# Attention kernel: projection units of the next head reordered and spread anew over the attention steps

## The chip, the cores and the metric

One core of a Trainium2 chip runs the whole kernel as one program. The metric is the device time of one execution in microseconds (us), the median of several runs. All engines (PE, the matrix engine; DVE, the vector engine; ACT, the scalar engine; POOL; and SP, which issues the DMAs) run their own instruction lists in order and meet through semaphores.

## What is computed

One layer of a streaming encoder over 1088 tokens (1024 prompt tokens, 64 sample tokens with 256 cached ones). The part that matters here is the latent attention with 8 heads; retention, gates, output products and the feed-forward part come after it.

```python
def mla_decompress(ckv, w_ukv):
    B, T, _ = ckv.shape
    kv = (ckv @ w_ukv).reshape(B, T, MLA_HEADS, NOPE_DIM + V_DIM)
    return kv[..., :NOPE_DIM], kv[..., NOPE_DIM:]
...
    q = (rms_norm(cq, q_norm_w) @ w_uq).reshape(B, S, MLA_HEADS, NOPE_DIM + ROPE_DIM)
    q = jnp.concatenate([q[..., :NOPE_DIM], rope(q[..., NOPE_DIM:], pos)], axis=-1)
...
    s = (jnp.einsum('bqhd,bkhd->bhqk', q[..., :NOPE_DIM], k_nope).astype(jnp.float32)
         + jnp.einsum('bqhr,bkr->bhqk', q[..., NOPE_DIM:], kpe).astype(jnp.float32)) * scale
    s = jnp.where(mask, s, jnp.finfo(jnp.float32).min)
    p = jax.nn.softmax(s, axis=-1)
    return jnp.einsum('bhqk,bkhe->bqhe', p.astype(v.dtype), v)
```

## The kernel before

Attention runs head by head (lines 98 to 140, `attention_steps`), and every engine goes through the same list of steps. A head has nine query tiles, in the order 8 (the sample tokens), 0, 1, ... 7. For each tile of head h there are four steps. **S** is the scores: PE writes them to PSUM (lines 1380 to 1403), DVE takes the maximum (2538 to 2541), ACT exponentiates (1908). **P**: DVE scales the probabilities by the reciprocal of the row sum (2546, 2547). **T**: PE transposes the probabilities (1414), ACT copies the high part (1923), DVE subtracts to the low part. **O** is the output product for a pair of tiles (1418 to 1436), which ACT copies out (1936). O34 below means head 3, product 4 (the sample tokens); O30 head 3, pair 0. Likewise S33 is head 3, tile 3. All operands are split in a high and a low part in the fp32r format; a low part is a subtraction on DVE (`low`, 2308 to 2310) that reads the same PSUM bank as ACT's copy of the high part.

Between these steps stand fill units (**F**), the projections of the next head, so that PE has work while DVE and ACT do the softmax: K0 to K2 (keys, fp32 products, line 1316, three column groups), V0 to V2 (values, 1322), Q0 to Q2 (queries), and for every second head R0 to R2 (the rotary parts of the queries of a pair of heads). K, Q and V units are copied by ACT (1796 to 1807) and then lowered by DVE. A unit R is not copied: DVE multiplies it with cosine and sine straight from PSUM (`rotate`, 2322 to 2328: one product and four quarter products with swapped rows), POOL adds the two (3067), and in the next step (**D**, `rotary_parts`) ACT copies the sum and DVE makes its low part. K0 also triggers the split of the next weight item (1811, 2454), and SP loads weights at K0 and R0 (844 to 846).

`counts` says how many fill units follow each of the nine tiles of a head. Per tile k the order is: P of the next tile, T of this one, O if a pair is complete, D, S of the tile after next, then `counts[k]` units. An odd head fills for an even one and has twelve units with R; an even head fills for an odd one and has nine.

Units and O products alternate between two PSUM banks (`unit_bank`, 561 to 563). A unit waits for the release of everything up to the unit two places before it in their common order:

```python
        def unit_free(u):

            return u - 1 if u >= 12 else max(0, u - 4)
```

`all_free` then waits until the entries 0 to u - 2 of that order have left PSUM (`p_free` for units, `o_free` for O products; 548 to 552 and 1310). For O products the same wait stands in line 1425. K, Q and V release their bank with DVE's low part, R with the end of `rotate`, O with ACT's copy. At the end of head 6, SP reloads the activations from memory for the retention projections, from the step of unit Q2 of head 7 (858 to 876).

Of the kernel before, what the change touches and what calls it, by code (L numbers as in the profile page):

```python
# [97 lines left out]
def attention_steps(head):  # L98

    order = [(h, tile) for h in (head, head + 1) if h < MH for tile in (8, 0, 1, 2, 3, 4, 5, 6, 7)]
    if head + 1 == MH:

        fill = [("R", 0, *unit) for unit in RET_UNITS]
        counts = (0, 0, 0, 1, 2, 3, 3, 3, 3)
    elif head % 2:
        fill = [("M", head + 1, *unit) for unit in (("K", 0), ("Q", 0), ("R", 0), ("K", 1), ("R", 1), ("Q", 1), ("Q", 2),  # L110
                                                    ("R", 2), ("K", 2), ("V", 0), ("V", 1), ("V", 2))]
        counts = (2, 0, 2, 2, 1, 2, 0, 2, 1)
    else:
        fill = [("M", head + 1, kind, g) for kind in "KQV" for g in range(NG)]
        counts = (0, 2, 0, 2, 0, 2, 0, 2, 1) if head else (0, 1, 0, 2, 0, 2, 0, 1, 1)
    steps = []
    if head == 0:
        steps = [("F", "M", 0, "V", g) for g in range(NG)] + [("S", 0, 8), ("S", 0, 0), ("P", 0, 8)]
        steps += [("F", *fill.pop(0)) for _ in range(2)]
    rotated = []  # L120
    for k, count in enumerate(counts):
        tile = order[k][1]
        if k + 1 < len(order):
            steps.append(("P", *order[k + 1]))
        steps.append(("T", head, tile))

        if k == 0 and head:
            steps.append(("O", head - 1, 3))
        elif k == 1 or k and tile % 2 == 0:
            steps.append(("O", head, 4 if k == 1 else tile // 2 - 1))  # L130
        steps += [("D", *unit) for unit in rotated]
        rotated = []
        if k + 2 < len(order):
            steps.append(("S", *order[k + 2]))
        for _ in range(count):
            what, h, kind, g = fill.pop(0)
            steps.append(("F", what, h, kind, g))
            if kind == "R":
                rotated.append((h, g))
    return steps + ([("O", head, 3)] if head + 1 == MH else [])  # L140
# [42 lines left out]
def build(nc, a, o):  # L183

    with ExitStack() as ctx:
# [343 lines left out]
        for h in range(MH):  # L529
            for s in attention_steps(h):  # L530
                if s[0] == "F":
                    p_order[s[1:]] = len(p_order)
                if s[0] == "O":
                    p_order["M", s[1], "O", s[2]] = len(p_order)
# [266 lines left out]
        def _(sp):  # L801
# [54 lines left out]
            for h in range(MH):  # L856
                for k, s in enumerate(attention_steps(h)):
                    if s == ("F", "M", MH - 1, "Q", NG - 1):

                        sp.wait_ge(p_done, p_order["M", MH - 1, "Q", NG - 1] + 1)  # L860
                        for t in range(KT):
                            sp.dma_start(xn_hi[:, t, :].bitcast(F32), xn_spill[:, 0, t, :]).then_inc(x_in[t], 16)
                    if s == ("F", "M", MH - 1, "V", 1):

                        sp.wait_ge(s_done, 9 * (MH - 1))
                        sp.wait_ge(kv_out, 32)
                        for t in range(3, KT):
                            sp.dma_start(xn_lo[:, t, :].bitcast(F32), xn_spill[:, 1, t, :]).then_inc(x_in[t], 16)
                        sp.wait_ge(p_free, own[p_order["M", MH - 2, "R", NG - 1] + 1])
                        sp.dma_start(cos128[:, :], a["cos128"]).then_inc(tables_in, 16)  # L870
                        sp.dma_start(sin128[:, :], a["sin128"]).then_inc(tables_in, 16)
                    if h == MH - 1 and k == 0:

                        sp.wait_ge(p_done, p_order["M", MH - 1, "V", NG - 1] + 1)
                        for t in range(3):
                            sp.dma_start(xn_lo[:, t, :].bitcast(F32), xn_spill[:, 1, t, :]).then_inc(x_in[t], 16)
                    if s[0] == "F":
                        items_ahead(*s[1:])
                    if s[0] == "O":
                        of_head, pair = s[1:]  # L880
                        n = o_index(of_head, pair)
                        c0, c1 = (SEQ, TOK) if pair == 4 else (pair * 2 * P, (pair + 1) * 2 * P)
                        sp.wait_ge(o_free, n + 1)
                        sp.dma_start(ym_spill[of_head, :, c0:c1], out_f[n % 2][:, 0:c1 - c0]).then_inc(o_out[n % 2], 16)
# [333 lines left out]
        def _(pe):  # L1218
# [153 lines left out]
            pe.wait_ge(var_done, 3)  # L1372
            for head in range(MH):
                for s in attention_steps(head):
                    if s[0] == "F":
                        fill(*s[1:])
# [2001 lines left out]
```

## Time and profile before

| | |
|---|---|
| time, median of 3 runs | 2035.52 us (2034.06 to 2036.26) |
| profiled execution, its own time | 2037.54 us |
| its span | 2035.7 us |
| PE busy | 1967.8 us, 97% |
| DVE busy | 1362.2 us, 67% |
| ACT busy | 831.6 us, 41% |
| POOL busy | 550.8 us, 27% |
| attention, heads 0 to 6 with their fill units | about 130 to 453 us of the span |

The profiled execution is 2.0 us above the median of the runs. The page gives busy time as a share of the whole span, over stages that are limited by different engines. For one stage the timeline of an engine is read: an entry in square brackets is idle time of that engine just ahead of the row, and what released it ("issue" where the profile shows nothing that did).

### The profile page before, as it was taken

To read this page: it belongs to the slowest core of one execution; us is meant where nothing else is said; L and a number is where in the kernel's file an instruction comes from. 1 tells how busy PE (TensorE), PEld (TensorE's weight loads), DVE (VectorE), ACT (ScalarE), POOL (GpSimd) and SP (SyncE) were. 2 spreads that over 40 slices of the span, in tenths; PEclk is the share of its full clock that TensorE was granted. 3 is DMA by queue.
4 is the path that set the end of the run, shared out by engine and by line. 5 is a ranking of instruction groups with operands and counts; after the bars stand their busy time and mean duration, and the time that the engine had idled before them with its cause. 6 is when DMAs were issued, how large, how long until landed. Compare 5 with 4: busy or idle time off the path is not lost.

```text
span 2035.7 us, 35899 instructions
## 1 busy us (share of the span) xinstructions
PE 1967.8 (97%) x14476; PEld 1900.5 (93%) x14476; DVE 1362.2 (67%) x2052; ACT 831.6 (41%) x1426; POOL 550.8 (27%) x438
## 2 busy tenths in 40 slices
PE   8999999999999999899999979999999999999998
PEld 8978888889989998899999979989999999999998
DVE  6567676765566555966668796765665656586676
ACT  6334545442222235455554424543333333343343
POOL 0110000001344443224142223044454444310012
PEclk9999999999999999999999989899999999999999
DMA  8301010142355465755755544123232222383322
GB/s 317 111 27 33 25 33 25 33 183 86 102 176 178 158 228 203 281 190 195 235 192 194 203 147 137 47 82 112 85 113 81 97 107 91 127 343 136 132 95 89
DMA packets 112724, 276.29 MB, mean 136 GB/s; under 512 B 13232, under 2 KB 29552, under 8 KB 106032
## 3 DMA queue, kind: packets, MB, share of 16 engines
q1 hardware_dynamic: 112560, 273.99, 38.4%
q8 instruction: 116, 1.90, 0.4%
q14 instruction: 48, 0.39, 0.1%
HBM read 188.79 MB, written 85.16 MB: 135 GB/s over the span
## 4 chain that ended last, share of the span: by engine, by line
PE 83%; DVE 11%; issue 2%; ACT 2%; DMA 1%; POOL 0%; SPq 0%; DVEq 0%; ACTq 0%; POOLq 0%
PE ps L1221 25%; PE ps L1222 24%; PE ps L1223 24%; PE ps L1316 1%; PE ps L1414 1%; DVE tmp L2317 1%; DVE negmax L2539 1%; PE ps L1322 1%; DVE t_lo L2310 1%; PE ps L1533 1%; DVE pt_lo L2310 1%; PE ps L1514 1%; PE ps L1510 1%; DVE s_lo L2310 1%; PE ps L1511 1%
## 5 line engine op out<-in xcount | busy, mean ns | idle before, releaser
L1221 PE MATMUL ps<-s_hi,t_hi 128*128 128x272 f32 x1344 | 394.1, 293 | 23.7 <-DVE s_lo L2310 21.7
L1222 PE MATMUL ps<-s_hi,t_lo 128*128 128x272 f32 x1344 | 391.8, 292 | 0.0
L1223 PE MATMUL ps<-s_lo,t_hi 128*128 128x272 f32 x1344 | 390.5, 291 | 0.0
L1221 PE MATMUL ps<-sx_hi,t_hi 128*128 128x272 f32 x1232 | 356.7, 289 | 0.5 <-issue 0.5
L1222 PE MATMUL ps<-sx_hi,t_lo 128*128 128x272 f32 x1232 | 356.8, 290 | 0.0
L1221 PEld LDWEIGHTS ps<-s_hi,t_hi 128*128 128x128 f32 x1344 | 257.8, 192 | 27.0 <-DVE s_lo L2310 13.9
L1223 PEld LDWEIGHTS ps<-s_lo,t_hi 128*128 128x128 f32 x1344 | 257.7, 192 | 0.0
L1222 PEld LDWEIGHTS ps<-s_hi,t_lo 128*128 128x128 f32 x1344 | 257.7, 192 | 0.0
L1223 PE MATMUL ps<-sx_lo,t_hi 128*128 128x272 f32 x880 | 255.3, 290 | 0.0
L1221 PEld LDWEIGHTS ps<-sx_hi,t_hi 128*128 128x128 f32 x1232 | 234.7, 191 | 0.7 <-issue 0.6
L1222 PEld LDWEIGHTS ps<-sx_hi,t_lo 128*128 128x128 f32 x1232 | 234.2, 190 | 0.0
L2310 DVE TENSOR_TENSOR t_lo<-t_row,t_hi 128x512 fp32r<-128x512 f32 x190 | 153.3, 808 | 90.8 <-ACT t_hi L1863 82.9
L1863 ACT ACTIVATE t_hi<-t_row 128x512 fp32r<-128x512 f32 x168 | 105.6, 629 | 178.5 <-PE ps L1223 176.1
L1221 PE MATMUL ps<-d_hi,dw_hi 128*128 128x272 f32 x616 | 177.8, 289 | 0.0
L1223 PE MATMUL ps<-d_lo,dw_hi 128*128 128x272 f32 x616 | 177.5, 288 | 0.0
L1222 PE MATMUL ps<-d_hi,dw_lo 128*128 128x272 f32 x616 | 177.2, 288 | 0.0
L1223 PEld LDWEIGHTS ps<-sx_lo,t_hi 128*128 128x128 f32 x880 | 166.9, 190 | 0.0
L2310 DVE TENSOR_TENSOR s_lo<-s_raw,s_hi 128x1088 fp32r<-128x1088 f32 x74 | 114.4, 1547 | 10.0 <-ACT s_hi L1879 9.0
L1908 ACT ACTIVATE p_exp<-ps,negmax,columns 64x320 f32<-64x320 f32 (+8 forms) x72 | 58.1, 807 | 153.9 <-DVE negmax L2540 153.8
L1221 PEld LDWEIGHTS ps<-d_hi,dw_hi 128*128 128x128 f32 x616 | 116.0, 188 | 0.1
L1222 PEld LDWEIGHTS ps<-d_hi,dw_lo 128*128 128x128 f32 x616 | 115.9, 188 | 0.1
L1223 PEld LDWEIGHTS ps<-d_lo,dw_hi 128*128 128x128 f32 x616 | 115.9, 188 | 0.0
(281 smaller groups left out, 4810.2 us busy)
## 6 DMA issues: line engine op xcount, KB each, us to landing
t_row<-in_weights SPq DMA_DIRECT2D x48, 512.0 KB, 5.6
s_raw<-s_x SPq DMA_DIRECT2D x21, 1088.0 KB, 5.6
w_stage<-in_weights SPq DMA_DIRECT2D x35, 512.0 KB, 3.9
s_y<-hg SPq DMA_DIRECT2D x44, 272.0 KB, 2.1
d_raw<-s_y SPq DMA_DIRECT2D x7, 1632.0 KB, 8.2
raw<-in_weights SPq DMA_DIRECT2D x22, 512.0 KB, 4.4
hg<-in_weights SPq DMA_DIRECT2D x22, 512.0 KB, 4.4
d_raw<-s_y SPq DMA_DIRECT2D x7, 1360.0 KB, 6.0
```

What stands on the lines that cost most here:

```text
L1221: nc.tensor.matmul(out, wh, xh, start=start, stop=False, skip_group_check=onto)
L1222: nc.tensor.matmul(out, wl, xh, start=False, stop=False, skip_group_check=onto)
L1223: return nc.tensor.matmul(out, wh, xl, start=False, stop=stop, skip_group_check=onto)
L1316: last = nc.tensor.matmul(ps[:, bank, 0:c1 - c0], w_full[:, slot, k, :], ckn[:, k, c0:c1], start=k == 0, stop=k == 1)
L1322: last = nc.tensor.matmul(ps[0:c1 - c0, bank, (t % 4) * P:(t % 4 + 1) * P], ckn[:, k, c0:c1], w_full[:, slot, 2 + k, :], start=k == 0, sto ...
L1414: last = nc.tensor.transpose(ps[0:w, 4 + t % 2, k * P:k * P + nq], p_exp[n % 2][0:nq, (k0 + k) * P:(k0 + k) * P + w], eye[0:nq, 0:nq])
L1510: nc.tensor.matmul(out, rq[b][:, c0:c1], state[:, :], start=True, stop=False)
L1511: nc.tensor.matmul(out, st_f[n % 2][0:L, 0:L], rv[b][0:L, c, :], start=False, stop=True).then_inc(z_done, 1)
L1514: nc.tensor.matmul(ps[:, 4, 0:DV], kd_f[n % 2][0:L, :], rv[b][0:L, c, :], start=True, stop=True).then_inc(u_done, 1)
L1863: nc.scalar.activation(t_hi[u % 4][:, :, :].rearrange("p k c -> p (k c)"), t_rows[row][:, p, :], ACT.Copy)\
L1908: nc.scalar.activation(p_exp[n % 2][0:nq, 0:nk], src, ACT.Exp, bias=negmax[0:nq, n % 2, 0:1], scale=q_col[0:nq, tile:tile + 1], accum_out= ...
L2310: return nc.vector.tensor_tensor(dst, full, high.bitcast(F32), ALU.subtract)
```

## The change

In `attention_steps`, two lists of counts and one order. In odd heads K1 goes ahead of R0, Q1 ahead of R1, and K2 moves from tile 5's fill (k = 5) to k = 6. In even heads but head 0 the nine units are spread as 1, 1, 1, 2, 0, 2, 0, 1, 1 instead of 0, 2, 0, 2, 0, 2, 0, 2, 1. Heads 0 and 7 are as they were.

```diff
@@ -107,12 +107,12 @@
     elif head % 2:
-        fill = [("M", head + 1, *unit) for unit in (("K", 0), ("Q", 0), ("R", 0), ("K", 1), ("R", 1), ("Q", 1), ("Q", 2),
+        fill = [("M", head + 1, *unit) for unit in (("K", 0), ("Q", 0), ("K", 1), ("R", 0), ("Q", 1), ("R", 1), ("Q", 2),
                                                     ("R", 2), ("K", 2), ("V", 0), ("V", 1), ("V", 2))]
-        counts = (2, 0, 2, 2, 1, 2, 0, 2, 1)
+        counts = (2, 0, 2, 2, 1, 1, 1, 2, 1)
     else:
         fill = [("M", head + 1, kind, g) for kind in "KQV" for g in range(NG)]
-        counts = (0, 2, 0, 2, 0, 2, 0, 2, 1) if head else (0, 1, 0, 2, 0, 2, 0, 1, 1)
+        counts = (1, 1, 1, 2, 0, 2, 0, 1, 1) if head else (0, 1, 0, 2, 0, 2, 0, 1, 1)
```

The order of units and O products in head 3 and head 4, before:

```
3: K0 Q0 O34 R0 K1 O30 R1 Q1 Q2 O31 R2 K2 O32 V0 V1 V2
4: O33 O44 K0 K1 O40 K2 Q0 O41 Q1 Q2 O42 V0 V1 V2
```

and after:

```
3: K0 Q0 O34 K1 R0 O30 Q1 R1 Q2 O31 R2 K2 O32 V0 V1 V2
4: O33 K0 O44 K1 K2 O40 Q0 Q1 O41 Q2 V0 O42 V1 V2
```

## Rows read from the trace of the kernel before

**Rows 1.** The page, busy engines; then windows: us, busy of PE, PEld, DVE, ACT, POOL.
```profile
PE 1967.8 (97%) x14476; PEld 1900.5 (93%) x14476; DVE 1362.2 (67%) x2052; ACT 831.6 (41%) x1426; POOL 550.8 (27%) x438
...
269.65:361.24 91.59, 87.61 (x569) 77.58 (x568) 66.01 (x160) 43.25 (x107) 4.89 (x8) 1.00 0.10 31
277.50:294.95 17.45, 16.03 (x100) 14.54 (x99) 15.79 (x34) 6.40 (x14) 2.03 (x2) 1.00 0.08 30
```

**Rows 2.** Timeline of PE, head 3: start, length, [idle before]: O30, R1, T34, R2, K2, T35, T36, V0, O33.
```profile
282.37 0.36 PE L1221 MATMUL ps<-pt_hi,v_hi 128*128 128x256 f32 x1 [1.42 <-issue]
...
284.92 0.34 PE L1221 MATMUL ps<-cqn_hi,w_hi 128*128 128x384 f32 x1
...
293.05 0.71 PE L1414 MATMUL ps<-eye,p_exp 128*128 128x128 f32 x5
...
297.05 0.34 PE L1221 MATMUL ps<-cqn_hi,w_hi 128*128 128x320 f32 x1
...
298.85 1.66 PE L1316 MATMUL ps<-ckn,w_full 128*128 128x448 f32 x4
...
300.35 0.82 PE L1414 MATMUL ps<-eye,p_exp 128*128 128x128 f32 x6
...
304.52 0.95 PE L1414 MATMUL ps<-eye,p_exp 128*128 128x128 f32 x7 [1.05 <-DVE pt_lo L2310]
...
308.15 3.84 PE L1322 MATMUL ps<-w_full,ckn 128*128 128x128 f32 x32
...
315.63 0.39 PE L1221 MATMUL ps<-pt_hi,v_hi 128*128 128x256 f32 x1
```

**Rows 3.** Timelines of DVE and ACT around R0 and K1 of head 3.
```profile
279.33 0.21 DVE L2540 TENSOR_SCALAR negmax<-negmax,columns 128x1 f32<-128x1 f32 x1
...
280.02 2.25 DVE L2317 TENSOR_TENSOR tmp<-ps,sin 32x384 f32<-32x384 f32 x4
282.30 0.62 DVE L2310 TENSOR_TENSOR k_lo<-ps,k_hi 128x448 fp32r<-128x448 f32 x1
...
279.57 0.78 ACT L1908 ACTIVATE p_exp<-ps,negmax,columns 128x512 f32<-128x512 f32 x1 [1.84 <-DVE negmax L2540]
...
280.66 0.54 ACT L1796 ACTIVATE k_hi<-ps 128x448 fp32r<-128x448 f32 x1 [0.22 <-PE ps L1316]
```

**Rows 4.** Timeline of DVE: P34, scaling of the probabilities for T34.
```profile
290.93 0.75 DVE L2547 TENSOR_SCALAR p_exp<-p_exp,rowsum 128x640 f32<-128x640 f32 x1
```

**Rows 5.** Timeline of DVE: Q2's low, end of S37's maximum, T37's low, K0's low.
```profile
296.42 0.49 DVE L2310 TENSOR_TENSOR q_lo<-ps,q_hi 128x320 fp32r<-128x320 f32 x1 [1.48 <-ACT q_hi L1807]
...
307.14 0.21 DVE L2540 TENSOR_SCALAR negmax<-negmax,columns 128x1 f32<-128x1 f32 x1
...
314.30 1.27 DVE L2310 TENSOR_TENSOR pt_lo<-ps,pt_hi 128x512 fp32r<-128x512 f32 x2
...
324.78 0.62 DVE L2310 TENSOR_TENSOR k_lo<-ps,k_hi 128x448 fp32r<-128x448 f32 x1 [1.26 <-ACT k_hi L1796]
```

**Rows 6.** Timelines: PE at T18 behind head 0, T40, T42, O43; DVE at T47's low.
```profile
174.01 0.36 PE L1414 MATMUL ps<-eye,p_exp 64*128 64x64 f32 x3 [0.45 <-DVE pt_lo L2310]
...
319.92 0.33 PE L1414 MATMUL ps<-eye,p_exp 128*128 128x128 f32 x1 [0.60 <-DVE p_exp L2547]
...
327.62 0.55 PE L1414 MATMUL ps<-eye,p_exp 128*128 128x128 f32 x3 [0.75 <-DVE p_exp L2547]
...
357.69 0.39 PE L1221 MATMUL ps<-pt_hi,v_hi 128*128 128x256 f32 x1
...
356.26 1.27 DVE L2310 TENSOR_TENSOR pt_lo<-ps,pt_hi 128x512 fp32r<-128x512 f32 x2
```

**Rows 7.** Timeline of PE: the first of three waits for reloaded activations, head 7.
```profile
462.33 0.41 PE L1221 MATMUL ps<-xn_hi,w_hi 128*128 128x384 f32 x1 [0.53 <-DMA xn_lo<-xn_spill]
```

**Rows 8.** PE: the gap ahead of V2 in head 0; windows after it, PEclk the seventh figure.
```profile
127.70 1.84 PE L1322 MATMUL ps<-w_full,ckn 128*128 128x128 f32 x12 [2.22 <-DVE q_lo L2310]
...
129.50:133.00 3.50, 3.44 (x13) 2.79 (x13) 3.33 (x10) 1.86 (x5) 0.00 (x0) 0.56 0.00 0
```

## What I predict and how

> **What bounds the kernel now.** The page first: PE is busy for 97% of the span and DVE for 67% [rows 1], so time can only come out of PE's gaps or go into new ones. The table by stretches, read over one odd and one even head, gives 91.59 us for the pair, of which PE is busy 87.61 and DVE 66.01 [rows 1]: about 4.0 us of PE gap a pair, and three such pairs (heads 1 to 6) are touched. That is the most the change can win, 12 us. PE's timeline names the gaps: 1.42 us ahead of O30 (the output product of head 3, pair 0) and 1.05 us ahead of the transposes T36 [rows 2]; in the even head 0.60 us ahead of T40 and 0.75 us ahead of T42 [rows 6]. The gap at O30 is put down to "issue". The code says what it was: a unit may start only when the unit two places before it in the order of units (O products included) has left PSUM. Two places before O30 is R0, whose four-piece rotation on DVE ends at 280.02 + 2.25 = 282.27 [rows 3], 0.10 us before O30. The change puts K1 there instead.
>
> The same stretch has a second reading. From 277.50 to 294.95 DVE is busy 15.79 of 17.45 us [rows 1], 90%, far above its share of the page. DVE runs its list strictly in order, so whatever is added to its wait there comes out at the next thing PE needs from it. That is P34, the scaling of the probabilities for T34: it ends at 290.93 + 0.75 = 291.68 [rows 4], T34 starts at 293.05 [rows 2]. The slack is 1.37 us.
>
> **Part 1, odd heads, K1 ahead of R0.** No instruction is added or removed, only order. Today DVE ends the scores' maximum at 279.33 + 0.21 = 279.54 and goes straight on to the rotation, because R0 is done on PE; K1's low part follows to 282.30 + 0.62 = 282.92 [rows 3]. The rotation covers K1's road over ACT: exp of S33 (279.57), then K1's copy, ended at 280.66 + 0.54 = 281.20 [rows 3]. Turned round, DVE waits for that copy (PE finishes K1 early, so the copy follows exp's accumulator read, which ends about 280.4: copy to 280.93), low part to 281.55, then the rotation of 2.81 us (279.46 to 282.27) to 284.36. Against 282.92 DVE is 1.44 us later. PE gains 282.37 - 281.65 = 0.72 at O30; the next unit, Q1, now has R0 two places before it and starts at about 284.45 instead of 284.92 [rows 2], 0.47 us early.
>
> **Part 2, Q1 ahead of R1.** The same thing again: Q1's low part now stands ahead of the rotation and waits for exp of S34 and the copy on ACT. From the end of a maximum to the start of such a low part DVE idles 1.48 us in one row and 1.26 in another [rows 5]. I take 1.4, near the two. DVE's lag at P34 is 1.44 + 1.4 = 2.9 us (P34 ends at about 294.6). PE is 0.47 early, the slack was 1.37: T34 starts at about 294.65, 1.6 us late. Of the rotary parts that follow, POOL's sum now begins at the rotation's later end with only P34 and one low part to cover it, which adds some 0.6: DVE's lag becomes 3.5 us.
>
> **Part 3, R2 and K2 apart.** R2 waits for Q2's release, today at 296.42 + 0.49 = 296.91 [rows 5] for a start at 297.05 [rows 2], so there is no slack: R2 starts 3.5 us late, at 300.55. Then come R2 (298.85 - 297.05 = 1.80), T35 and S37 (304.52 - 300.35 less the gap of 1.05, so 3.1) and K2 (300.35 - 298.85 = 1.50): 306.95 [rows 2]. T36 needs the low half of T35, which lags too, and starts at about 307.2, 2.7 us after today's 304.52. K2 as a cover hides the old gap of 1.05, as meant. But K2's low part now stands behind the maximum of S37 on DVE. That maximum ends at 307.14 + 0.21 = 307.35 today [rows 5], about 310.5 after; the exp behind it runs over 1024 columns, against 768 for the wait of 1.48, so I take 1.75 us of waiting, and the low part takes 0.62 as K1's does [rows 3]: K2 is released at 312.9. V0 has K2 two places before it. PE comes to V0 at 307.2 + (308.15 - 304.52) = 310.8 [rows 2] and waits 2.1 us: V0 starts 4.8 us late. The head ends at O33, which today waits for the last low half of T37 (314.30 + 1.27 = 315.57 [rows 5], O33 at 315.63 [rows 2]); DVE's chain behind V1 carries it to about 320.3. Sum for an odd head: **+4.7 us**. Bounds: if DVE's chain were to absorb all, the two gaps go and nothing comes, -2.5; if every lag adds and none overlaps (three waits of 1.75 on top of today, and 0.6 for POOL), +5.9.
>
> **Part 4, even heads.** K0 goes ahead of T40 and fills its gap of 0.60; K2 goes ahead of T42, whose P42 slips a little because K0's copy and the weight split behind it now stand before T40 on ACT: of 0.75 about 0.4 remains. Q0 then has K2 two places before it, and K2's low part is behind the maximum of S43 and exp: 0.4 is lost. From Q0 on PE is 0.8 us ahead. At the head's end one value unit instead of two stands ahead of T47. O43 starts at 357.69, 0.16 us after the last low half (356.26 + 1.27 = 357.53) [rows 6], so DVE's chain ends the head, not PE; worked out in the same way, its maximum of S47 slips by 1.0 because V0's low part now precedes it, and the part saves about that at the end. Head 0 already has these last counts, and PE waits 0.45 us for a low half of T07 there [rows 6]. So what is won in the middle is waited away: **0 us**, between -1.35 (both gaps gone for good) and +0.5.
>
> SP's queue moves along: the weight loads at K0 and R0 are issued behind the same stores, a long time ahead of their use, and cost nothing. In head 6, SP's reload of the activations starts when Q2 of head 7 is done, and PE waits three times at its end, 0.53 us at the first [rows 7]. A wait late in head 6 is taken off these: -0.6 us in all.
>
> **Sum.** 3 x 4.7 + 3 x 0 - 0.6 = +13.5 us. The profiled execution took 2037.54 us (span 2035.7), 2.0 us above the median of 2035.52; the shift is carried over as it is: 2051.0 for such an execution, 2049.0 for the median. Behind head 6 PE's work is unchanged and follows PE.
>
> **Rivals.**
> A, the forecast: DVE's order becomes the bound of the odd heads. 2049, own range 2042 to 2056 (odd heads at 2.3 to 5.9 each, even heads at 0 to +0.5, and on the low side -0.2).
> B, faster: the gap at O30 and the one at T36 go and DVE catches up inside the stretches where it idles (1.48 and 1.26 us in the two rows of [rows 5]). Its place is T34: it decides in this direction if DVE's lag at P34 stays below the slack of 1.37 us, so if a low part put ahead of a rotation costs DVE under 0.7 us each. Price: up to 3 x (1.42 + 1.05) = 7.4 and up to 3 x 1.35 = 4.0 from the even heads, 2035.5 - 9 = 2026 with most of it realised. Against it: the 90% of rows 1 and the idle pattern; for it: copies could start earlier since PE runs K first.
> C, no change: DVE loses as in A up to T34 but later waits overlap, so that the even heads' gains pay for it; 2035.
> D, much slower: the clock. After the gap of 2.22 us ahead of the third value unit of head 0 the granted clock is 0.56 over 129.5 to 133.0 [rows 8], part of it at the lower of the two levels (1.2 GHz), and the gap of 1.42 at O30 did not bring it down (1.00 over 277.50 to 294.95 [rows 1]). A has two gaps of about 1.7 and one of 2.1 in each odd head. If one stretch of 3.5 us such as that of rows 8 falls in each of three to nine places, it costs about 1.6 each: 5 to 14 us more, 2058 taken.
> The Trainium skill, "TensorE: Matmul & The Clock Gate", Part 1, says that "the default state is throttled, and activity releases the throttle". By that rule a PE that waits more pays twice, which is D; the stretch after the long gap agrees with it, and the one after 1.42 us shows that a short gap can go free.
> E: the edit acts only as a renaming of order without effect on any wait. Excluded for practical purposes, since O30's predecessor by two places does change.
>
> **Chances.** A 0.68, D 0.14, B 0.10, C 0.08, E 0. About 0.2% (4 us) is what a measurement of this kernel can tell from no change. One in a hundred of A is counted as no change. Faster 0.10, same 0.09, slower 0.81. The range leaves out B and the ends of D: 2036 to 2062.
>
> **What would show it.** In the changed kernel's odd heads: O30 about 0.7 us earlier after S33 with a smaller gap; K1's and Q1's low parts each with over 1.2 us of idle released by an ACT copy; a PE gap of 1.3 to 2 us ahead of T34 put down to p_exp; one of about 1.7 ahead of R2 and 2 ahead of V0, both with no plain releaser or a DVE low part; none ahead of T36 over 0.5. The pair lasts about 96.3 us. In the even heads the gap ahead of T40 is gone, and the head keeps its length. Wrong if T34 follows Q2 with no gap: then DVE had more slack than I read, and B holds. If the clock shows stretches of half speed in heads 1 to 6, D holds.

## The result, and the profile after

The changed kernel takes 2053.68 us (median of 4 runs, 2053.21 to 2056.19) against 2035.79 us: 17.9 us or 0.9% slower, ratio 1.0092 with a 95% interval of 1.0074 to 1.0109. Its profiled execution took 2056.19 us with a span of 2054.4, 18.7 above the span before. The forecast was 13.5 us slower.

The page of the changed kernel, span and busy engines, hardly shows it: PE is busy for 96% instead of 97%, DVE for 67% as before.

```profile
span 2054.4 us, 35899 instructions
...
PE 1974.2 (96%) x14476; PEld 1904.2 (93%) x14476; DVE 1370.2 (67%) x2052; ACT 830.6 (40%) x1426; POOL 549.3 (27%) x438
```

The table by stretches does (columns as in [rows 1]: length, busy of PE, PEld, DVE, ACT, POOL, granted clock). First the kernel before, from O03 to O63, that is from head 1's first output product to head 7's:

```profile
174.51:449.72 275.21, 262.82 (x1699) 232.77 (x1699) 198.64 (x482) 129.61 (x314) 14.65 (x21) 1.00 0.14 48
```

Then the same six heads after the change, and within head 3 the pair of heads of [rows 1], the two value units V0 and V1, and a stretch of head 5:

```profile
174.90:468.80 293.90, 270.08 (x1699) 237.08 (x1699) 203.95 (x481) 128.86 (x314) 14.74 (x21) 0.98 0.14 46
...
276.83:375.15 98.32, 90.22 (x568) 79.08 (x567) 67.81 (x160) 43.03 (x107) 4.93 (x8) 0.98 0.10 28
...
321.18:326.37 5.19, 5.19 (x34) 5.19 (x33) 2.36 (x6) 1.30 (x3) 0.00 (x0) 0.67 0.07 25
399.50:403.00 3.50, 2.48 (x12) 2.47 (x13) 3.36 (x6) 1.04 (x2) 0.62 (x1) 0.62 0.00 0
```

The six heads grew by 293.90 - 275.21 = 18.69 us, the whole 18.7. PE's gaps rose from 12.4 to 23.8 us, and its busy time by 7.3, for the most part because some of the matmuls ran at a lower granted clock; not all of it is that, as in e5_q1_only below PE is busy 2.3 us longer in these heads at a granted clock of 1.00. The pair of heads 3 and 4 takes 98.32 instead of 91.59.

Where the gaps are, PE's timeline of head 3 tells, with the same places as [rows 2] (O30, T34, R2, T36, then the new one, S48, then V0 and O33). Subtract 7.18 to compare with [rows 2]; that is how much later K0 of this head started.

```profile
288.82 0.36 PE L1221 MATMUL ps<-pt_hi,v_hi 128*128 128x256 f32 x1 [0.70 <-issue]
...
302.21 1.05 PE L1414 MATMUL ps<-eye,p_exp 128*128 128x128 f32 x5 [2.11 <-DVE p_exp L2547]
307.48 0.38 PE L1221 MATMUL ps<-cqn_hi,w_hi 128*128 128x320 f32 x1 [0.76 <-issue]
...
315.07 0.95 PE L1414 MATMUL ps<-eye,p_exp 128*128 128x128 f32 x7 [1.13 <-DVE pt_lo L2310]
320.43 0.33 PE L1221 MATMUL ps<-k_hi,q_hi 128*64 128x320 f32 x1 [2.28 <-issue]
321.18 5.36 PE L1322 MATMUL ps<-w_full,ckn 128*128 128x128 f32 x32
...
329.73 0.39 PE L1221 MATMUL ps<-pt_hi,v_hi 128*128 128x256 f32 x1
```

The gap at O30 fell from 1.42 to 0.70. In exchange PE waits 2.11 at T34 for P34, 0.76 at R2 and 2.28 at S48; and the gap at T36, which K2's move was to cover, is still 1.13. DVE's timeline around these places, to be read with [rows 3 to 5]:

```profile
288.09 0.62 DVE L2310 TENSOR_TENSOR k_lo<-ps,k_hi 128x448 fp32r<-128x448 f32 x1 [1.37 <-ACT k_hi L1796]
...
289.19 2.25 DVE L2317 TENSOR_TENSOR tmp<-ps,sin 32x384 f32<-32x384 f32 x4
...
291.68 1.15 DVE L2547 TENSOR_SCALAR p_exp<-p_exp,rowsum 128x512 f32<-128x512 f32 x1
...
293.67 1.12 DVE L2310 TENSOR_TENSOR qr<-tmp,qr 64x384 fp32r<-64x384 f32 x2 [0.25 <-ACT qr L1823]
...
297.44 0.56 DVE L2310 TENSOR_TENSOR q_lo<-ps,q_hi 128x384 fp32r<-128x384 f32 x1 [1.42 <-ACT q_hi L1807]
...
300.96 1.19 DVE L2547 TENSOR_SCALAR p_exp<-p_exp,rowsum 128x640 f32<-128x640 f32 x1
...
319.70 0.62 DVE L2310 TENSOR_TENSOR k_lo<-ps,k_hi 128x448 fp32r<-128x448 f32 x1 [1.80 <-ACT k_hi L1796]
```

K1's, Q1's and K2's low parts each have DVE idle ahead of them, 1.37, 1.42 and 1.80 us, released by ACT's copy. And P34 takes 1.19 us where it took 0.75 [rows 4]. That was not expected.

In head 4 the gaps at T40 and T42 are gone. It has one of 0.40 at Q0 and one of 0.47 at T58:

```profile
345.05 0.41 PE L1221 MATMUL ps<-cqn_hi,w_hi 128*128 128x384 f32 x1 [0.40 <-issue]
...
371.10 0.36 PE L1414 MATMUL ps<-eye,p_exp 64*128 64x64 f32 x3 [0.47 <-DVE pt_lo L2310]
```

One measure serves for all runs below: the length of a head on PE, from the first matmul of its product O of the head before (24 matmuls, as at 315.63 and 357.69 in [rows 2, 6]) to the same matmul of the next head. The lengths are those of one profiled execution of each kernel. Where the clock stays up they repeat within 0.1 us from one odd head to the next, far closer than whole runs, which spread over 1 to 6 us.

| kernel | odd heads 1, 3, 5 | even heads 2, 4, 6 | whole run against the kernel before |
|---|---|---|---|
| before | 49.56, 49.51, 49.50 | 42.05, 42.06, 42.53 | |
| changed | 56.47, 56.47, 54.79 | 41.89, 41.88, 42.38 | +17.9 us, 1.0092 [1.0074, 1.0109] |
| e1_even_only | 49.54, 49.54, 49.54 | 42.09, 41.99, 42.53 | -1.7, 0.999 [0.9981, 0.9999] |
| e2_order_only | 52.89, 52.81, 52.83 | 41.80, 42.10, 42.52 | +9.1, 1.0046 [1.0031, 1.0061] |
| e3_k2_later | 51.54, 51.51, 53.15 | 41.72, 41.72, 42.16 | +7.6, 1.0041 [1.0026, 1.0056] |
| e4_copies_first | 50.66, 50.62, 50.62 | 42.10, 42.12, 42.51 | +1.9, 1.0013 [1.0004, 1.0023] |
| e5_q1_only | 51.52, 51.50, 51.51 | 41.82, 42.07, 42.25 | +6.2, 1.003 [1.0019, 1.0041] |
| e6_k1_only | 50.93, 50.86, 50.87 | 41.81, 41.80, 42.25 | +3.7, 1.002 [1.001, 1.0029] |
| e7_pool_held | 58.72, 59.56, 58.24 | 41.89, 42.13, 42.34 | +25.5, 1.0125 [1.011, 1.014] |
| c1_k1_earlier | 50.09, 50.04, 50.03 | 42.09, 42.07, 42.52 | +1.2, 1.0009 [1.0, 1.0018] |
| c2_k1_earlier_copies | 48.92, 48.85, 48.88 | 41.15, 41.14, 41.13 | -5.3, 0.9974 [0.9964, 0.9985] |
| c3_before_copies | 48.36, 48.34, 48.35 | 42.53, 42.55, 42.98 | -3.3, 0.9985 [0.9975, 0.9994] |
| c4_even_copies | 48.35, 48.33, 48.35 | 41.15, 41.15, 41.14 | -6.5, 0.9965 [0.9953, 0.9978] |

The differences in us are of medians, each against the runs of the kernel before on the same chip.

### The profile page after: what moved, and what is told of

Same layout as the page of the kernel before. It is cut to its first block, busy times and chain, and to the rows that moved or that the text cites. A ratio compares the mean times of both kernels' runs of the same rounds, so it can differ in the third digit from the quotient of the medians.

```text
span 2054.4 us, 35899 instructions
## 1 busy us (share of the span) xinstructions
PE 1974.2 (96%) x14476; PEld 1904.2 (93%) x14476; DVE 1370.2 (67%) x2052; ACT 830.6 (40%) x1426; POOL 549.3 (27%) x438
## 4 chain that ended last, share of the span: by engine, by line
PE 82%; DVE 11%; issue 3%; ACT 2%; DMA 1%; POOL 1%; SPq 0%; DVEq 0%; ACTq 0%; POOLq 0%
PE ps L1221 25%; PE ps L1223 24%; PE ps L1222 24%; PE ps L1322 1%; DVE tmp L2317 1%; PE ps L1316 1%; DVE negmax L2539 1%; PE ps L1414 1%; DVE t_lo L2310 1%; DVE pt_lo L2310 1%; PE ps L1533 1%; ACT p_exp L1908 1%; PE ps L1514 1%; PE ps L1510 1%; PE ps L1511 1%
```

## The experiments

**The parts of the change.** Theory M is the forecast's: DVE goes through its list in order, and a low part put ahead of a rotation, or behind a maximum, leaves it waiting for ACT. The first run takes the even heads alone.

```diff
-        counts = (0, 2, 0, 2, 0, 2, 0, 2, 1) if head else (0, 1, 0, 2, 0, 2, 0, 1, 1)
+        counts = (1, 1, 1, 2, 0, 2, 0, 1, 1) if head else (0, 1, 0, 2, 0, 2, 0, 1, 1)
```

> Only the new counts of the even heads. Theory M (the odd heads lose because DVE, which runs in order, must wait at a low part put ahead of a rotation or behind a maximum; the even heads end on DVE's chain and neither gain nor lose): the gap ahead of T40 goes, 0.4 us appears ahead of a query unit and 0.45 ahead of the next head's first transposes, each even head about 0.4 us shorter, 2034 to 2036. Rival E (the even heads' new spread pays, the odd heads eat it): 2031 to 2032. Rival L (the even heads lose part of the 18 us): above 2038.

Measured 2035.23 against 2036.96, which is 1.7 less by the medians, and the heads themselves have the length of before, 42.09 and 41.99 against 42.05 and 42.06. In head 4 the gaps at T40 and T42 are gone, and 0.42 at a query unit and 0.46 at T58 took their place. Moving four units per head gave nothing. DVE's chain still ends the head: O43 starts 0.06 us after T47's low half. Theory M's figure of 0.4 per head was too high, and the 1.7 us of the whole runs are not found in these heads.

Then the order alone, K1 ahead of R0 and Q1 ahead of R1, with all counts as before:

```diff
-(("K", 0), ("Q", 0), ("R", 0), ("K", 1), ("R", 1), ("Q", 1), ("Q", 2),
+(("K", 0), ("Q", 0), ("K", 1), ("R", 0), ("Q", 1), ("R", 1), ("Q", 2),
```

> Only K1 ahead of R0 and Q1 ahead of R1 in the odd heads; all counts as before, K2 stays with R2. Theory M: DVE's two extra waits of some 1.4 us stay, so the gap of about 2.1 us ahead of T34 stays and R2 starts late; no wait of the sample scores S48 for K2; about +3.3 us in each odd head, 2045. Rival K (the loss is the later K2 alone): the gap at O30 halves and nothing comes, 2033.

Measured +9.1 us, and +3.3 in each odd head, the figure forecast. PE's gaps in head 3: 0.70 at O30, 2.12 at T34, 0.51 at T36, none at S48. Each odd head also has a stretch at a lower granted clock behind T34 (0.66 over 297.30 to 301.00 in head 3). T36 starts no later by it: 41.69 us from the head's start, and 41.81 in head 3 of the changed kernel, which has no such stretch there.

```profile
283.92 0.36 PE L1221 MATMUL ps<-pt_hi,v_hi 128*128 128x256 f32 x1 [0.70 <-issue]
...
297.31 1.05 PE L1414 MATMUL ps<-eye,p_exp 128*128 128x128 f32 x5 [2.12 <-DVE p_exp L2547]
...
310.09 0.95 PE L1414 MATMUL ps<-eye,p_exp 128*128 128x128 f32 x7 [0.51 <-DVE pt_lo L2310]
```

Next K2's move alone, in the old order:

```diff
-        counts = (2, 0, 2, 2, 1, 2, 0, 2, 1)
+        counts = (2, 0, 2, 2, 1, 1, 1, 2, 1)
```

> Only K2 of the odd heads moved from tile 5's to tile 6's fill; order of units as before (R0 ahead of K1, R1 ahead of Q1). Theory M: K2's low part stands behind the maximum and exp of S37, S48 waits for it, the gap ahead of T36 shrinks from 1.05 to 0.3: about +1.7 us in each odd head, 2041. Rival O (only the order of K1 and Q1 costs): the gap ahead of T36 is filled, 2033.

Measured +7.6, and +2.0 in heads 1 and 3. The wait of S48 for K2 is there in full, and T36's gap did not shrink:

```profile
305.79 0.96 PE L1414 MATMUL ps<-eye,p_exp 128*128 128x128 f32 x7 [1.14 <-DVE pt_lo L2310]
311.15 0.33 PE L1221 MATMUL ps<-k_hi,q_hi 128*64 128x320 f32 x1 [2.28 <-issue]
```

DVE's rows say why: the rotation of R2, P36 and T35's low part, first before, then in this run.

```profile
300.34 1.99 DVE L2317 TENSOR_TENSOR tmp<-ps,sin 32x320 f32<-32x320 f32 x4
...
303.08 0.69 DVE L2547 TENSOR_SCALAR p_exp<-p_exp,rowsum 128x896 f32<-128x896 f32 x1
...
303.69 1.02 DVE L2310 TENSOR_TENSOR pt_lo<-ps,pt_hi 128x512 fp32r<-128x512 f32 x2
```

```profile
301.51 1.99 DVE L2317 TENSOR_TENSOR tmp<-ps,sin 32x320 f32<-32x320 f32 x4
...
303.73 1.19 DVE L2547 TENSOR_SCALAR p_exp<-p_exp,rowsum 128x896 f32<-128x896 f32 x1
304.95 1.02 DVE L2310 TENSOR_TENSOR pt_lo<-ps,pt_hi 128x512 fp32r<-128x512 f32 x2
```

From the rotation's end, 303.50, to the end of the low part, 305.97, are 2.47 us. In the kernel before it was 302.33 to 304.71, 2.38, with K2's low part of 0.62 in between. So taking K2's low part out gave DVE nothing: P36 now takes 1.19 us where it took 0.69.

The two parts of the change add up: 3.3 + 2.0 = 5.3, and head 5 of the changed kernel is 54.79 - 49.50 = 5.29 longer. Heads 1 and 3 are another 1.68 longer; that is the clock, as the section on the prediction shows. Head 5 of e3_k2_later has the same 1.6, and heads 1 and 3 of that run, with the same gap of 2.28 at S48, do not. The windows from S48 on, head 3 and head 5:

```profile
311.15:315.60 4.45, 4.45 (x39) 4.41 (x40) 3.10 (x6) 1.57 (x5) 0.00 (x0) 1.00 0.08 29
404.40:410.34 5.94, 5.94 (x38) 5.88 (x38) 3.11 (x6) 1.69 (x5) 0.00 (x0) 0.71 0.06 22
```

**The two halves of the order.** Q1 and K1 each alone:

```diff
-(("K", 0), ("Q", 0), ("R", 0), ("K", 1), ("R", 1), ("Q", 1), ("Q", 2),
+(("K", 0), ("Q", 0), ("R", 0), ("K", 1), ("Q", 1), ("R", 1), ("Q", 2),
```

> Of the whole change only Q1 ahead of R1 in the odd heads. Theory M (DVE waits for ACT's copy behind exp): the gap of 1.43 at O30 stays; Q1's low part idles DVE 1.4 us, POOL's sum now runs beside the scaling P34 and lengthens it by about 0.45, so P34 is 1.9 us late against a slack of 1.37: a gap of 0.5 ahead of T34, and R2 about 1.4 late; about +1.3 us in each odd head, 4 us over the kernel before. Rival K (K1's place alone costs): 0.

```diff
-(("K", 0), ("Q", 0), ("R", 0), ("K", 1), ("R", 1), ("Q", 1), ("Q", 2),
+(("K", 0), ("Q", 0), ("K", 1), ("R", 0), ("R", 1), ("Q", 1), ("Q", 2),
```

> Of the whole change only K1 ahead of R0 in the odd heads. Theory M: DVE's lag of 1.35 us stays within the slack of 1.37 at T34, the gap at O30 falls from 1.43 to 0.70; R2, which had no slack, is late by up to 1.3: together between 0 and +0.8 us in each odd head, 0 to 2.5 us over the kernel before. With e5 and this one small, the sum of the two parts in e2 (+9 us) would come from the slack being used up once. Rival K (K1's place alone costs): +9 us.

Q1 alone costs 2.0 us in each odd head (expected 1.3), K1 alone 1.37 (expected 0 to 0.8). The idea that the slack at T34 is used up once was wrong: 2.0 + 1.37 = 3.4, just what both cost together (3.3). Only the gap of T34 behaved so: 0.51 with Q1 alone, none with K1 alone, 2.12 with both.

```profile
294.64 1.05 PE L1414 MATMUL ps<-eye,p_exp 128*128 128x128 f32 x5 [0.51 <-DVE p_exp L2547]
299.91 0.38 PE L1221 MATMUL ps<-cqn_hi,w_hi 128*128 128x320 f32 x1 [0.77 <-issue]
```

With K1 alone PE waits at Q2, which has R1 two places before it, and at R2, 0.68 each:

```profile
291.78 0.38 PE L1221 MATMUL ps<-cqn_hi,w_hi 128*128 128x320 f32 x1 [0.68 <-issue]
298.47 0.38 PE L1221 MATMUL ps<-cqn_hi,w_hi 128*128 128x320 f32 x1 [0.68 <-issue]
```

**The cause: ACT's order.** If DVE's idle time ahead of the low parts is the cause, it must go when ACT copies first and exponentiates afterwards. This is the changed kernel with that single difference, on ACT alone, for K1, Q1 and K2 of the odd heads:

```diff
+            def copies_first(head):
+                steps = attention_steps(head)
+                for i in range(len(steps) - 1):
+                    if head % 2 and steps[i][0] == "S" and steps[i + 1][0] == "F" \
+                            and steps[i + 1][3:] in (("K", 1), ("Q", 1), ("K", 2)):
+                        steps[i], steps[i + 1] = steps[i + 1], steps[i]
+                return steps
+
             for head in range(MH):
-                for s in attention_steps(head):
+                for s in copies_first(head):
```

> The changed kernel, with ACT's copies of K1, Q1 and K2 in odd heads put ahead of the exp that stands just before them in its list; PE, DVE and POOL keep the changed order. Theory M: DVE finds its operand ready and the three idle times of 1.3 to 1.8 us ahead of these low parts go; the gap ahead of T34 is gone and the one ahead of S48 shrinks to under 1.2; total 2034 to 2040, so 14 to 19 us below the changed kernel. Rival Q (DVE's own order, the rotation put later in its list, is what costs, whatever ACT does): within 3 us of the changed kernel's 2053.7. Rival X: exp is delayed by the copies and the time rises over 2054.

Measured 2038.89, 1.9 us over the kernel before and 16 us less than the change costs, so rival X is out, and rival Q as the main cause. The odd heads fell to 50.62, 4.2 below the changed kernel's head 5; heads 1 and 3 lost their 1.7 us at the lower clock as well. DVE's rows show no idle time ahead of K1's and Q1's low parts:

```profile
280.55 0.61 DVE L2318 TENSOR_TENSOR k_lo<-ps,k_hi 128x448 fp32r<-128x448 f32 x1
...
284.80 1.15 DVE L2555 TENSOR_SCALAR p_exp<-p_exp,rowsum 128x512 f32<-128x512 f32 x1
289.05 0.55 DVE L2318 TENSOR_TENSOR q_lo<-ps,q_hi 128x384 fp32r<-128x384 f32 x1
292.56 1.21 DVE L2555 TENSOR_SCALAR p_exp<-p_exp,rowsum 128x640 f32<-128x640 f32 x1
```

and PE's gaps are 0.77 at T34, where none was expected, and 0.37 at S48, against 2.11 and 2.28; the one at T36 stays. What is left over the kernel before is 1.1 us a head. The scalings still take 1.15 and 1.21, which is the likely reason; no run takes that away alone.

```profile
293.83 1.05 PE L1414 MATMUL ps<-eye,p_exp 128*128 128x128 f32 x5 [0.77 <-DVE p_exp L2555]
299.10 0.38 PE L1221 MATMUL ps<-cqn_hi,w_hi 128*128 128x320 f32 x1 [0.75 <-issue]
306.70 0.96 PE L1414 MATMUL ps<-eye,p_exp 128*128 128x128 f32 x7 [1.13 <-DVE pt_lo L2318]
310.16 0.33 PE L1221 MATMUL ps<-k_hi,q_hi 128*64 128x320 f32 x1 [0.37 <-issue]
```

**Why the scalings doubled.** In the changed kernel POOL's sum of a rotation runs from 291.53 for 1.01 us, to 292.54, and P33, whose row starts at 291.68, ends at 292.83:

```profile
291.53 1.01 POOL L3067 TENSOR_TENSOR tmp<-tmp,tmp 128x384 f32<-128x384 f32 x1 [14.07 <-DVE tmp L2317]
```

Before, a low part stood between rotation and scaling and took most of that time. The sum and P33 of the kernel before:

```profile
282.35 1.01 POOL L3067 TENSOR_TENSOR tmp<-tmp,tmp 128x384 f32<-128x384 f32 x1 [12.08 <-DVE tmp L2317]
...
283.03 0.62 DVE L2547 TENSOR_SCALAR p_exp<-p_exp,rowsum 128x512 f32<-128x512 f32 x1
```

P33 ends at 283.65 there, 1.38 us after the rotation's end at 282.27. In the changed kernel it is 1.39 (291.44 to 292.83), with nothing in between. So behind the rotation K1's low part cost DVE nothing, and ahead of it its own 0.62 us come on top of the wait.

The next run is the changed kernel in which POOL waits until the scaling is through:

```diff
-                for s in attention_steps(h):
+                steps = attention_steps(h)
+                for i, s in enumerate(steps):
                     if s[0] == "F":
+                        if s[1] == "M" and s[3] == "R":
+                            ahead = next(x for x in steps[i:] if x[0] == "P")
+                            pool.wait_ge(prob_done, s_index(*ahead[1:]) + 1)
                         fill(*s[1:])
```

> The changed kernel, with POOL's sum of a rotation held back until DVE has scaled the probabilities that follow it (P33, P34, P36). Theory G (DVE's scaling and POOL's sum, both on SBUF, run one after the other, so P33 to P36 take 1.15 to 1.19 us instead of 0.5 to 0.7 once no low part stands between them and the rotation): the three scalings fall to 0.5, 0.55 and 0.7 us. The rotary parts come later by about as much, so the time stays within 3 us of 2053.7. Rival H (the scaling is long for another reason, such as ACT or PE on the same memory): they stay at 1.15 to 1.19.

The scalings fell as theory G had it, from 1.15 to 0.49 and from 1.19 to 0.56. The time did not stay: +25.5, another 7.6 us, where I had expected less than 3. The rotary low part that follows now waits 1.64 us where the changed kernel had 0.25. Some of the 7.6 us may be the clock: it was granted 0.97 over the six heads, against 0.98 in the changed kernel.

```profile
293.03 0.49 DVE L2547 TENSOR_SCALAR p_exp<-p_exp,rowsum 128x512 f32<-128x512 f32 x1
...
295.74 1.12 DVE L2310 TENSOR_TENSOR qr<-tmp,qr 64x384 fp32r<-64x384 f32 x2 [1.64 <-ACT qr L1823]
...
303.04 0.56 DVE L2547 TENSOR_SCALAR p_exp<-p_exp,rowsum 128x640 f32<-128x640 f32 x1
```

So the collision is real, and taking it away by waiting costs more than it. The low part that before stood between rotation and scaling did the useful thing: it is DVE work that reads PSUM and one operand in SBUF, next to a sum that reads SBUF twice. It took 0.62 us there, beside the sum [rows 3], and the same 0.62 at 288.09, where POOL has nothing to do. The Trainium skill, "SBUF — State Buffer", section "Who interferes with whom", calls the pair that DVE and GpSimd share "an exclusive lock": the instruction that comes second is blocked until the first is through, and a `tensor_scalar` may take the pair. The rows agree: in the changed kernel's head 3, P33, P34 and P36 end 0.29, 0.35 and 0.48 us after POOL's sum, each 0.20 or 0.21 less than the 0.49, 0.56 and 0.69 us that it takes alone in e7_pool_held. All but those 0.2 us comes behind the sum.

**Looking for a better version.** One way to have K1 ahead of R0 without DVE's wait is to put it a tile earlier, where DVE idles anyway:

```diff
-(("K", 0), ("Q", 0), ("R", 0), ("K", 1), ("R", 1), ("Q", 1), ("Q", 2),
+(("K", 0), ("Q", 0), ("K", 1), ("R", 0), ("R", 1), ("Q", 1), ("Q", 2),
...
-        counts = (2, 0, 2, 2, 1, 2, 0, 2, 1)
+        counts = (2, 1, 1, 2, 1, 2, 0, 2, 1)
```

> The kernel before, with K1 of the odd heads moved a tile earlier (counts 2, 1, 1, 2, 1, 2, 0, 2, 1, order K0 Q0 K1 R0 R1 Q1 Q2 R2 K2), into DVE's idle time of 0.83 us ahead of P32. Theory M: O30 no longer waits for R0 and DVE gains nothing to wait for at R0, so the gap of 1.43 at O30 goes; P33 runs beside POOL's sum and is 0.5 us longer, a gap of up to 0.8 ahead of T34: -1.4 to 0 us in each odd head, 0 to 4 us under the kernel before.

A miss: the gap at O30 is gone, yet odd heads are 0.5 longer (50.04), with 0.69 at Q2 and 0.66 at R2, and not at T34 as expected. P33 takes 1.15 us here too. Removing the largest single gap of [rows 2] from PE did not make the head shorter.

Next, the same with the even heads' new counts and ACT's copy ahead of exp in all heads. The rule of `copies_first` is now: any unit directly behind a scores step, but K0, V2 and R.

> c1 with the new counts of the even heads, and in every head ACT's copy of the first unit behind a scores step (not K0, V2 or R) ahead of that step's exp. Theory M: the idle times of 1.3 to 1.8 us of DVE ahead of first low parts go, so gaps ahead of T34, T36 and the even heads' T42 shrink: 5 to 9 us under the kernel before. Rival X (exp is on the way of the next scores and P; delaying it by a copy costs as much as it gives): within 2 us of c1.

5.3 us faster than the kernel before, in the range expected. To see which part does it, ACT's order alone on top of the kernel before:

```diff
+                    if steps[i][0] == "S" and steps[i + 1][0:2] == ("F", "M") \
+                            and steps[i + 1][3:] not in (("K", 0), ("V", 2), ("R", 0), ("R", 1), ("R", 2)):
+                        steps[i], steps[i + 1] = steps[i + 1], steps[i]
```

> The kernel before in all orders and counts, with only ACT's copies of the first unit behind a scores step (not K0, V2 or R) put ahead of that step's exp. Theory M (DVE's idle times ahead of first low parts cost wherever DVE ends a stretch): the even heads' units K2, Q1 and V0 and the odd heads' Q2 and V0 are released earlier, odd heads 0.3 to 0.6 us and even heads 0.3 to 0.9 us shorter, 2032 to 2034. Rival X (exp is on the way): 2036 or more.

3.3 us faster. The odd heads win 1.15, more than expected; the even heads do not win, they lose 0.5. Their two value units V0 and V1 stand behind the same scores, and only V0's copy goes ahead of exp: V1's stands behind it, and DVE idles 1.10 us ahead of V1's second low part in head 4, where it idled 0.21 before. Last, this with the even heads' new counts:

> c3 with the new counts of the even heads; odd heads in the order of before (R0 ahead of K1, R1 ahead of Q1). Against c2, which puts K1 a tile earlier: theory M and G give the odd heads the wait of 1.43 at O30 back and take from them the longer P33, 0 to +0.5 us each, 2030 to 2033. Rival: K1 earlier is what won in c2, then 2034 or more.

2030.28 us, 6.5 faster than the kernel before (0.9965, 0.9953 to 0.9978) and some 24 below the changed one (17.9 + 6.5): the best of all. The odd heads are as in c3. The even heads fall to 41.15, 1.4 below c3 and 0.9 below the kernel before. Against c2 the odd heads win another 0.5, where they were expected to lose up to that, although the gap of 1.42 at O30 is back. So of the change the new spread of the even heads is worth having, once ACT's order lets DVE follow, and the new order of the odd heads is not.

```profile
280.28 0.36 PE L1221 MATMUL ps<-pt_hi,v_hi 128*128 128x256 f32 x1 [1.42 <-issue]
...
301.71 0.96 PE L1414 MATMUL ps<-eye,p_exp 128*128 128x128 f32 x7 [0.32 <-DVE pt_lo L2318]
```

## Why the prediction came out, and where it missed

The direction and the mechanism in the odd heads were right; the size was 13.5 for 17.9, and terms of part 2 and part 3 missed. By the steps:

- **Part 1** (K1 ahead of R0): DVE's idle time ahead of K1's low part 1.37, forecast 1.4 (279.54 to 280.93). O30 starts at 288.82 - 7.18 = 281.64, forecast 281.65. The release of R0 came at 291.44 - 7.18 = 284.26, forecast 284.36.
- **Part 2** (Q1 ahead of R1): idle time 1.42, forecast 1.4. But P34 ends at 302.15 - 7.18 = 294.97 and not at 294.6, and T34 starts at 295.03, forecast 294.65. The missing term is the scaling itself, 1.19 for 0.75; I had looked at what the new order does to the sum on POOL, and not at what POOL does to DVE beside it. The 0.6 us that were priced for the rotary parts behind P34 did not come: from P34's end to the end of their low part are 1.90 us before (291.68 to 293.58) and 1.89 after (302.15 to 304.04). DVE's lag stayed at 3.3 us, forecast 3.5.
- **Part 3**: R2 starts at 300.30, forecast 300.55, which is luck in part: the missing 0.44 us of P34 and the 0.6 too many offset each other. The gap ahead of R2 is 0.76 and not about 1.7. T36 at 307.89, forecast 307.2: the gap that K2 was to cover stayed at 1.13, forecast under 0.5. That step was wrong, as e3 shows: K2 moved from ahead of T35 to behind S37, so PE's work ahead of T36 is what it was, and DVE's chain to T35's low part did not get shorter. The wait for K2 was forecast at V0. It is at S48, which stands before it: line 1388 makes the sample scores of a head wait until all its keys and queries are released, and the forecast had only the rule of two places. So the 0.75 us of S48 no longer run ahead of the wait. K2's own release was well placed: 313.14 (319.70 + 0.62 - 7.18), forecast 312.9. V0 starts at 314.00 against 312.95. Of the pair of heads 3 and 4, 96.3 us were forecast and 98.32 measured.
- **The sum of an odd head**: forecast 4.7, shown by head 5 as 5.3 and by e2 and e3 as 3.3 + 2.0. The rest of heads 1 and 3, 1.7 each, is **rival D** in small. In head 3 V0 and V1 took 5.19 us at a granted clock of 0.67 where they took 3.68 before and 3.56 in head 5. Head 5 had its stretch at the lower level (1.2 GHz) too, at 399.5 to 403.0 with 0.62, but where PE waits for DVE anyway: its gap at R2, 0.76 in head 3, is gone, and nothing was added to the time. D was priced at 1.6 a stretch, three to nine stretches that all count; there were three in these heads, and two counted.
- **Part 4** (even heads): forecast 0, measured -0.17 in the changed kernel and within 0.1 in e1. The gap of 0.4 at Q0 and that of some 0.45 at the end are where they were expected.
- **The reload** at the end of head 6: forecast -0.6. Of the three waits of 0.53, 0.53 and 0.49 [rows 7], 0.33 and 0.54 remain, so -0.7.
- **Rival B** asked that a low part put ahead of a rotation cost DVE under 0.7 us. It cost 1.4. Rival C needed the even heads' gains to pay for the odd ones' loss; they gave 0.17 each, against 5.3.

Summed with what was measured: 3 x 5.3 + 2 x 1.7 - 3 x 0.17 - 0.7 = 18.1, for a span that grew by 18.7. The 0.6 us between them lie outside the six heads, 0.4 of them ahead of head 1, where the program is unchanged.

What stays open: at which gap the clock falls. The same gaps of 2.1 and 2.3 us in three heads of the changed kernel brought it down in different places, and in e3_k2_later the same gap of 2.28 brought it down in one head of three. Head 0 is the same in all these kernels, and behind its gap of 2.22 us the clock is at 0.56 in [rows 8] and at 1.00 in e5_q1_only. So that two stretches counted in the profiled execution, and not three or none, is not explained. It was not tried to keep K2 at its new place without S48's wait, and the collision of POOL and DVE was taken apart only by holding POOL back, not by putting other DVE work in between.

## What to carry to other kernels

A gap on the busiest engine that is released by a buffer can be closed by reordering, but look first at the engine that frees the buffers: ask for each instruction moved forward whether its operand is ready when the in-order engine comes to it, and what covered that wait so far. Here a rotation straight from PSUM covered ACT's exp and copy, and swapping them cost 1.4 us of waiting each, and the low part's own 0.6 us, which had been free behind the rotation. The cheap remedy was on the third engine: copies that release others go ahead of the long exp in its list.

A busy share of 67% says little; 90% over 17 us, with the distance between a result's end and its use, said where most of the time would go.

## What the runs showed of the hardware

- DVE's scaling of probabilities in place (512 columns) takes 0.49 us alone and 1.15 us when it starts just behind POOL's sum of two SBUF operands (1.01 us); 640 columns, 0.56 and 1.19; 896 columns, 0.69 and 1.19. It ends 0.29, 0.35 and 0.48 us after POOL's instruction. DVE's low part, with one operand in PSUM, takes 0.62 us beside such a sum and alone.
- The granted clock went to its lower level behind gaps of some 2 us between matmuls, but not behind each of them. The gap of 2.28 at S48 stands ahead of the stretch at 0.67 in head 3 of the changed kernel and of that at 0.71 in head 5 of e3_k2_later; in heads 1 and 3 of e3_k2_later the clock stayed at 1.00 behind it. The gap of 2.22 in head 0 [rows 8] is there in e5_q1_only too, where the clock stayed at 1.00. With gaps of up to 1.43 in heads 1 to 6, in the kernel before, e1 and c4, it stayed at 1.00 in these heads. The Trainium skill, "TensorE: Matmul & The Clock Gate", Part 1, has it that activity releases the throttle. The trace agrees in so far as the stretches in heads 1 to 6 stand behind waits of PE. In the changed kernel they cost 1.7 us in each of two heads, and nothing in the third, where PE waited for DVE soon after.
